# First layer's inverse roots as exp(-0.5 ln v) with one Newton step, in place of square root and reciprocal

### What does this kernel compute?

```python
def _rms(x, g):
    return x * lax.rsqrt(jnp.mean(x * x, axis=-1, keepdims=True) + EPS) * g

def _layernorm(x, g, b):
    xc = x - jnp.mean(x, axis=-1, keepdims=True)
    return xc * lax.rsqrt(jnp.mean(xc * xc, axis=-1, keepdims=True) + LN_EPS) * g + b

# first layer
k, v = split(_rms(mem, g) @ w_mem_kv);  k = _rms(k, k_g)       # for both layers
a, g, mq = split(_rms(x, norm_mix) @ w_in_a);  mq = _rms(mq, mem_q_norm)
c = silu(_layernorm(causal_dwconv(a * sigmoid(g)), ln_a_g, ln_a_b))
m = mem_attend(mq, k, v)                                      # softmax over 256 memory rows
x = x + concat([c, m]) @ w_out_a
...                                                           # FFN, second layer, FFN
```

### Which lines change?

The memory queries', memory keys' and layer norm's roots of the first layer take the branch `inverted=True`: on ScalarE a natural logarithm and an exponential with scale -0.5 where there was one square root; on VectorE three small instructions of a Newton step where there was one reciprocal. In step 12 a table set that holds both functions is loaded, ahead of that step's weight split. The roots of the norms over 1024 channels, and that of the memory's rows in step 5, keep the square root.

```diff
             def tile_end(s):
                 if kind != "v":
-                    root(cols_of(s), inverted=s >= S_B)
+                    root(cols_of(s), inverted=True)
...
                 if s in tiles:
                     tile_sq(s)
+                if s == 2 * CC:
+                    act.preload_act_table_set("natural_log_exp_and_others")
...
                 split_hi(s + 2)
...
                 if s in (S_MEM + 3, S_MEM + 6):
-                    root(2 * MEM)
+                    root(2 * MEM, inverted=True)
...
                 if l == 0:
-                    root(T)
+                    root(T, inverted=True)
...
-                root_out(n, rr[:, 0:n], inverted=s >= S_B)
+                root_out(n, rr[:, 0:n], inverted=True)
...
-                root_out(2 * MEM, rr[:, 0:2 * MEM])
+                root_out(2 * MEM, rr[:, 0:2 * MEM], inverted=True)
...
-            root_out(T, rr[:, :])
+            root_out(T, rr[:, :], inverted=True)
```

### What does the profiler show before the change?

How to read it: one execution, slowest core, us unless ns; L and a number is a source line. 1 busy time by engine, 2 the same in 40 slices (tenths; PEclk the granted TensorE clock), 3 DMA queues, 4 the chain that set the end, 5 groups by cost and what they waited for, 6 DMA issues and landing times.

```text
span 1448.7 us, 28167 instructions
## 1 busy us (share of the span) xinstructions
PE 1378.8 (95%) x11024; PEld 1284.8 (89%) x11024; DVE 861.9 (59%) x1721; ACT 516.2 (36%) x856; POOL 188.7 (13%) x245
## 2 busy tenths in 40 slices
PE   5999988999999999999999898898999999999997
PEld 5777767999999999999888776778999999999997
DVE  5444567566635663567776677775766436644652
ACT  4422356344312221224543444443534212221232
POOL 3323412220000000002102322320200000000001
PEclk8999999999999999999999999999999999999999
DMA  8344452243333333322323433332432333333222
GB/s 242 101 108 106 109 170 63 81 139 87 87 88 89 88 87 89 89 77 85 86 83 88 124 103 114 108 101 64 117 88 87 87 88 88 87 88 88 84 76 68
DMA packets 227822, 141.51 MB, mean 98 GB/s; under 512 B 9275, under 2 KB 217872, under 8 KB 227671
## 3 DMA queue, kind: packets, MB, share of 16 engines
q1 hardware_dynamic: 219295, 117.96, 28.8%
q0 software_dynamic: 7840, 21.89, 5.1%
q10 hardware_dynamic: 584, 0.23, 0.1%
HBM read 126.19 MB, written 7.85 MB: 93 GB/s over the span
## 4 chain that ended last, share of the span: by engine, by line
PE 79%; DVE 11%; ACT 4%; issue 2%; SPq 2%; DMA 1%; ACTq 1%; DVEq 0%
PE acc L549 64%; PE acc L764 3%; PE psT L706 3%; SPq L452 2%; DVE softmax_stats L2136 1%; ACT exps L1528 1%; PE acc L561 1%; DVE w_lo L1667 1%; ACT w_hi L1207 1%; PE psX L561 1%; DVE xa_lo L1712 1%; DVE psX L2134 1%; PE psT L1017 1%; DVE root_row L1700 1%; DVE x_resid L2019 0%
## 5 line engine op out<-in xcount | busy, mean ns | idle before, releaser
L549 PE MATMUL acc<-xa_hi,w_hi 128*128 128x272 f32 x1760 | 372.8, 293 | 6.9 <-DVE w_lo L1667 6.9
L549 PE MATMUL acc<-xa_hi,w_lo 128*128 128x272 f32 x1760 | 365.1, 289 | 0.0
L549 PE MATMUL acc<-xa_lo,w_hi 128*128 128x272 f32 x1760 | 363.9, 288 | 0.0
L1207 ACT ACTIVATE w_hi<-w_raw 128x1024 fp32r<-128x1024 f32 (+1 forms) x202 | 206.8, 1024 | 378.3 <-PE acc L549 346.4
L1667 DVE TENSOR_TENSOR w_lo<-w_raw,w_hi 128x1024 fp32r<-128x1024 f32 (+1 forms) x202 | 240.0, 1188 | 94.0 <-ACT w_hi L1207 92.5
L549 PEld LDWEIGHTS acc<-xa_hi,w_hi 128*128 128x128 f32 x1760 | 278.0, 189 | 17.9 <-issue 9.0
L549 PEld LDWEIGHTS acc<-xa_lo,w_hi 128*128 128x128 f32 x1760 | 277.5, 189 | 0.0
L549 PEld LDWEIGHTS acc<-xa_hi,w_lo 128*128 128x128 f32 x1760 | 275.9, 189 | 0.0
L549 PE MATMUL acc<-xb_hi,w_hi 128*128 128x272 f32 x896 | 194.0, 298 | 2.0 <-DVE xb_lo L2082 2.0
L549 PE MATMUL acc<-xb_hi,w_lo 128*128 128x272 f32 x896 | 185.3, 288 | 0.0
L549 PE MATMUL acc<-xb_lo,w_hi 128*128 128x272 f32 x896 | 184.7, 288 | 0.0
(11 more groups left out here) (338 smaller groups left out, 1723.7 us busy)
## 6 DMA issues: line engine op xcount, KB each, us to landing
w_raw<-in_w_up SPq DMA_DIRECT2D x88, 512.0 KB, 3.8
w_raw<-in_w_down SPq DMA_DIRECT2D x32, 512.0 KB, 3.9
w_raw<-in_w_in_a SPq DMA_DIRECT2D x14, 512.0 KB, 4.3
glu_shifted<-glu_rows SPq DMA_DIRECT2D x96, 67.5 KB, 2.0
w_raw<-in_w_down SPq DMA_DIRECT2D x16, 384.0 KB, 3.4
w_raw<-in_w_kv SPq DMA_DIRECT2D x12, 512.0 KB, 3.9
k_pages<-in_cache_k POOLq DMA_DIRECT2D x96, 64.0 KB, 2.3
v_pages<-in_cache_v SPq DMA_DIRECT2D x96, 64.0 KB, 2.1
```

The lines of the kernel that those rows point to most:

```text
L549: last = nc.tensor.matmul(acc[slot][:, c, 0:n], w, x[:, k, c * n:(c + 1) * n], start=(k == 0 and q == 0), stop=(k == kb - 1 and q == 2))
L1207: nc.scalar.activation(whi[:, slot % 2, 0:n], wraw[:, slot, 0:n], ACT.Copy).then_inc(w_hi_ready, 1)
```

### How long did it take before?

| | before |
|---|---|
| median of 3 runs (lowest, highest) | 1452.32 us (1451.43, 1452.55) |
| profiled execution: time, span | 1450.41 us, 1448.7 us |
| granted TensorE clock, mean | 0.99 |
| TensorE matmul busy | 1378.8 us, 95% |
| VectorE busy | 861.9 us, 59% |
| ScalarE busy | 516.2 us, 36% |
| chain that ended last, by engine | PE 79%, DVE 11%, ACT 4% |

### Did it help?

About level: a run takes 0.18% more time than it did.

| | before | after |
|---|---|---|
| median of 20 runs each (lowest, highest) | 1452.13 us (1449.89, 1454.09) | 1454.86 us (1453.01, 1456.45) |
| ratio to before, 95% interval | | 1.0018 (1.0012 to 1.0025) |
| profiled execution: time, span | 1450.41, 1448.7 us | 1454.68, 1453.0 us |

The account below looks back on a forecast made before the run. The prediction took a serial chain between engines to bound the changed stretch, TensorE the rest; key roots +1.1, layer norm +0.1 and query roots 0 to 0.3 made about +1.3 us: 1453.5 us, range 1451.6 to 1455.0.

Parts of the forecast that it names:

- The key roots: First layer's two memory-key roots: both stand on the serial chain, +0.55 us a root, +1.1 us together.
- The removed table loads: Table switches ahead of the attention's exponentials and the layer norm's square root: removing them is worth nothing.
- the moved load: Remaining table load, moved ahead of a weight split: the wait for shifted rows should swallow it, adding nothing.
- strongest way to a measurable loss: Moved load delays split, tap blocks and VectorE's queue by 1.28 us, TensorE finds them late: 1455.4 us; slower 0.09.
- The layer norm: Layer norm's root: about half a microsecond of slack under the swish's table load, so +0.1 us.
- The two memory-query roots: Memory-query roots run beside matmuls: 0 to 0.3 us added.

### Why the time came out as it did

The change costs 2.6 us (1.7 to 3.6). The main cause is two things of like size: the two memory-key roots, 0.6 us each, and the table load that it puts ahead of a weight split, 0.9 us; the layer norm adds 0.25 us. Each is the added length of a stage in the profiled trace, and they sum to 2.35 us. What is left, 0.3 us, is below what the timing tells.

The forecast was 1453.5 us, about 1.3 us more than before, in a range up to 1455.0. The measured 1454.86 us lies inside that range, at its upper edge: the loss is twice the forecast one, and most of what the forecast lacks, 0.9 of 1.3 us, is a table load that it took to be free. The key roots were foreseen; that the time still fell into the range is owed to the range's width, and is luck in part.

- **The key roots were right, in direction and size.** The prediction said that a root in the new form is 0.55 us longer and that both memory-key roots stand on the path that sets the end: +1.1 us. Measured in the trace they are 0.60 us longer each, 1.2 together. At the second one, as forecast, the longer root delays a weight split that is queued behind it. With three more Newton steps in each, and the load behind the split, both stages grew by 1.88 us, one to one, and the kernel took 7.3 us (5.2 to 9.3) more than before. With these roots put back and the load moved behind the split, it was at +0.6 us (-0.9 to 1.9).
- **The removed table loads were worth nothing, as predicted.** ScalarE waited for VectorE at both places, ahead of the attention's first exponential and ahead of the layer norm's root, 3.45 and 0.42 us behind the load; after the change it waits 5.10 and 1.72 us there. The Trainium skill, "ScalarE: Activation LUTs", section "Table sets: the hidden batching unit", advises to batch calls by table set; the trace has two loads fewer for it, and no time, for they ran in ScalarE's idle time.
- **The step that failed is the sentence that the moved load lies in a stretch that waits for shifted rows and should be swallowed.** It was sized at 0 and measures 0.9 us. TensorE's wait for those rows (the gated convolution's input, shifted by a tap) was only about 0.1 us, and it comes after the first products of step 14. Those need the accumulator, which VectorE frees in an instruction that stands behind the split's low part, the tap blocks (the convolution's weights) and a convolution sum in its queue. The load delays the split by 1.40 us, so the whole queue is late; about 0.5 us of that was slack, and TensorE waits 0.78 us. With the load put behind the split in the change, this wait was gone from the trace, while the time, 2.2 us (0.9 to 3.5) over before, can't tell 0.9 us; with the old kernel's own load put ahead of the split, and nothing else, it was back at 0.78 us, and the kernel took 1.6 us (0.3 to 2.9) longer than before. The prediction had named the late queue of VectorE as its strongest way to a measurable loss, at 1455.4 us, and gave every loss over 0.2% a chance of 0.09. The queue was late as it said; what TensorE then lacked was the accumulator, ahead of its wait for shifted rows and not behind it.
- **The layer norm was sized at 0.1 and measures 0.25 us.** The table load of the swish covers the longer root for the first swish, as forecast. But the first low part of the swish's output stands in VectorE's queue behind four scalings, which all start later. Before, it waited for its high part, which ScalarE ended at 244.04; after, the high part ends at 248.10, and the fourth scaling, which starts at 247.74, holds it. VectorE after, and before:

```profile
245.22 2.00 DVE L1978 TENSOR_TENSOR conv_out<-conv_out,root_row 128x544 f32<-128x544 f32 x3
...
248.37 0.72 DVE L1982 TENSOR_TENSOR xb_lo<-conv_out,xb_hi 128x544 fp32r<-128x544 f32 x1
```

```profile
240.68 2.00 DVE L1976 TENSOR_TENSOR conv_out<-conv_out,root_row 128x544 f32<-128x544 f32 x3
...
244.07 0.73 DVE L1980 TENSOR_TENSOR xb_lo<-conv_out,xb_hi 128x544 fp32r<-128x544 f32 x1
```

  From the variance (243.09 after, 239.05 before) to the first scaling it is 2.13 us instead of 1.63, and to the low part 5.28 instead of 5.02: half of the root's 0.5 us is absorbed, where the forecast had all but 0.1.
- **The two memory-query roots were given 0 to 0.3 us and cost 0.01.** From the products with shifted rows to the first key's sums, the stretch in which they run beside products, nothing more was added.

The two profiled spans differ by 4.3 us, more than the medians do. 1.09 us of that is there before any instruction differs, and 0.86 us is the attention, where TensorE was at half clock for longer; two other kernels with the new key roots show -0.28 and -0.50 us in that stretch, so it isn't the change's.

What stays open: with only the key roots put back, the kernel timed at +2.9 us (1.5 to 4.5), no less than the change, although its trace shows the 1.2 us gone. Its profiled execution lost 2.58 us behind the stretch, where its clock was lower; why its other executions were slow too was not found: they have no trace, and their mean granted clocks, 0.985 to 0.991, don't order them by time. So the split of the loss into load and roots rests on the traces; the times agree with it within their intervals but for this one, whose changed stages add 1.2 us, and don't prove it alone.

### What carries over to other kernels?

A table load taken away where its engine idled gave nothing here, and one put ahead of other work cost 0.9 us, though the engine idles soon after: place it behind the last instruction that somebody waits for. To judge whether a wait swallows a delay, follow the delayed queue to all that it frees, and look for what TensorE needs first, not for the wait next door. A few tiny dependent instructions, here of 0.2 us each, count in full when the value that they make is the next stage's input.

### What did the runs show of the hardware?

A table load between two instructions of ScalarE took 1.28 us and pushed the second one back by 1.40 us; three loads in a row took 3.86 us. The inverse root by logarithm, exponential and one Newton step took 0.60 us longer than square root and reciprocal, from the variance to the spread row, on 16 elements a partition.

TensorE's clock fell after gaps of like length in some executions and not in others. After one wait of 1.74 us in the output product it stayed at 1.00 in the traces of before and of the change, and was at 0.50 (1.2 GHz) from 264 to 266 us with the key roots put back, where the products behind the wait took 1.5 us longer. In the attention it fell in every trace, for different lengths; the windows view of the change, and of before:

```profile
210.00:214.00 4.00, 4.00 (x17) 3.02 (x17) 2.45 (x9) 2.59 (x8) 0.73 (x1) 0.50 0.25 66
214.00:218.00 4.00, 4.00 (x18) 2.90 (x18) 2.25 (x8) 2.24 (x7) 0.73 (x1) 0.75 0.25 66
```

```profile
210.00:214.00 4.00, 4.00 (x23) 3.18 (x22) 2.91 (x10) 2.59 (x8) 0.73 (x1) 0.86 0.33 109
214.00:218.00 4.00, 4.00 (x26) 3.21 (x25) 3.84 (x10) 3.02 (x9) 2.00 (x2) 1.00 0.19 53
```

Such falls move a single execution by 1 us and more, not much less than the change itself.
